# A two-layer hybrid trunk: one per-token sum for each expert layer, experts, first spill block and combine in one block, and changes of the compress and scan stages

**Trace summary.** One profiled execution on the slowest core, in us unless ns is written; L12 is line 12 of the kernel. 1 busy time (PEld: TensorE's weight loads), 2 busy tenths in 40 slices (PEclk: granted clock), 3 DMA queues, 4 the chain that ended last, 5 costly groups with the idle time before them and its releaser, 6 DMA issues. The chain is left out here.

```text
span 3565.3 us, 34088 instructions
## 1 busy us (share of the span) xinstructions
PE 3267.0 (92%) x11305; PEld 1711.2 (48%) x11305; DVE 1184.3 (33%) x2527; ACT 669.7 (19%) x1238; POOL 657.9 (18%) x867
## 2 busy tenths in 40 slices
PE   8999987799999999999999598589899999999976
PEld 4445443754447544444444245544464444444432
DVE  0013334765444422222121374912363221222114
ACT  1012443176401111111111022110010111111100
POOL 0011324011100022222222016600001222222210
PEclk9999998599998999999999799799999999999988
DMA  3011302000212399999997533031116999999964
GB/s 120 24 44 64 134 1 57 4 1 1 84 65 87 130 340 343 348 346 338 348 345 262 190 84 65 30 119 48 71 46 236 345 344 343 351 339 333 344 209 154
DMA packets 165791, 636.06 MB, mean 178 GB/s; under 512 B 44916, under 2 KB 60084, under 8 KB 115380
## 3 DMA queue, kind: packets, MB, share of 16 engines
q1 hardware_dynamic: 126996, 529.47, 39.7%
q0 software_dynamic: 38688, 105.19, 11.2%
HBM read 564.32 MB, written 105.91 MB: 188 GB/s over the span
## 5 line engine op out<-in xcount | busy, mean ns | idle before, releaser
L1649 PE MATMUL m1e_ps_gu<-m_w,m1e_xT 128*128 128x512 f32 x1024 | 462.6, 595 | 1.2 <-DMA m_w<-in_l_w_up 0.9
L1649 PE MATMUL m0e_ps_gu<-m_w,m0e_xT 128*128 128x512 f32 x1024 | 462.5, 595 | 1.0 <-DMA m_w<-in_l_w_up 0.8
L1649 PEld LDWEIGHTS m1e_ps_gu<-m_w,m1e_xT 128*128 128x128 f32 x1024 | 185.8, 191 | 187.8 <-issue 186.7
L1649 PEld LDWEIGHTS m0e_ps_gu<-m_w,m0e_xT 128*128 128x128 f32 x1024 | 185.8, 191 | 187.8 <-issue 185.7
L1248 POOL DMA_INDIRECT m_work<-h,m_idx x128 | 133.4, 1042 | 663.7 <-DVE m_idx L1245 631.5
L1672 PE MATMUL m0e_ps_y<-m_w,m0e_aT 128*128 128x512 f32 x512 | 230.2, 592 | 1.0 <-DVE m0e_aT L1749 1.0
L1672 PE MATMUL m1e_ps_y<-m_w,m1e_aT 128*128 128x512 f32 x512 | 230.2, 592 | 1.0 <-DVE m1e_aT L1749 1.0
L298 PE MATMUL proj_ps_mm<-proj_w,proj_xT 128*128 128x512 f32 (+1 forms) x512 | 198.8, 544 | 0.0
L1672 PEld LDWEIGHTS m1e_ps_y<-m_w,m1e_aT 128*128 128x128 f32 x512 | 97.2, 190 | 123.1 <-issue 123.1
L1672 PEld LDWEIGHTS m0e_ps_y<-m_w,m0e_aT 128*128 128x128 f32 x512 | 97.2, 190 | 123.1 <-issue 123.1
L298 PEld LDWEIGHTS proj_ps_mm<-proj_w,proj_xT 128*128 128x128 f32 x512 | 95.6, 190 | 90.3 <-issue 85.1
(11 more groups left out here) (526 smaller groups left out, 4760.6 us busy)
## 6 DMA issues: line engine op xcount, KB each, us to landing
m_w<-in_l_w_gate SPq DMA_DIRECT2D x129, 1024.0 KB, 8.3
m_w<-in_l_w_up SPq DMA_DIRECT2D x129, 1024.0 KB, 17.8
m_w<-in_l_w_down SPq DMA_DIRECT2D x129, 1024.0 KB, 22.2
sums<-sb_zeros SPq DMA_DIRECT2D x32, 512.0 KB, 5.7
m_w<-sums SPq DMA_DIRECT2D x32, 512.0 KB, 11.9
proj_w<-in_l_w_in SPq DMA_DIRECT2D x5, 2048.0 KB, 8.1
h<-m0h_acc SPq DMA_DIRECT2D x16, 512.0 KB, 2.7
ao_xr<-in_x SPq DMA_DIRECT2D x8, 512.0 KB, 4.0
```

What stands on the lines that cost most here:

```text
L1649: x = pe.matmul(ps_gu[:, s % 2, :], xT[:, s % 2, c, :], M.gu(s, c), start=(c == 0), stop=(c == KC - 1))
```

**Timings so far.**

| what | value |
|---|---|
| time, median of 3 | 3572.17 us (3566.75 to 3580.99) |
| time of the profiled execution | 3567.09 us |
| span of its profile | 3565.3 us |
| busy: TensorE, VectorE, ScalarE, GpSimd | 3267.0, 1184.3, 669.7, 657.9 us |
| granted TensorE clock, mean of the span | 0.949 of full speed |
| GLU products of the output stage (line 2589), 256 matrix instructions | 110.3 us |
| last expert of layer 1: start of its last products, scatter issued | 3446.04 us, 3451.36 us |
| spill block of layer 1: gather issued, its transposes, its scatter issued | 3463.66, 3472.06, 3492.91 us |
| GpSimd: tick (line 1606) to start of its scatter, and the issue of one scatter (line 1253) | 0.70 us, 1.56 to 1.59 us |
| combine of layer 1: first load issued, first product, TensorE from tile to tile | 3504.91, 3509.87, 5.15 us |
| one scan step, from one start of VectorE's first product to the next | 13.0 us |

**Reference program.**

```python
def hybrid_attention_mixer(x, ...):
    ...
    kc_blk = (kc_tok[:, :, cmp_idx] + cmp_pos_k).reshape(B, G, n_cmp, CMP_LEN * d)
    vc_blk = (vc_tok[:, :, cmp_idx] + cmp_pos_v).reshape(B, G, n_cmp, CMP_LEN * d)
    k_cmp = jax.nn.gelu(kc_blk @ cmp_k_w1) @ cmp_k_w2
    v_cmp = jax.nn.gelu(vc_blk @ cmp_v_w1) @ cmp_v_w2
    ...
        p_c = masked_softmax(s_c, cmp_end[None, :] <= t[:, None])
        imp = jnp.einsum('bgrqn,nm->bgqm', p_c, overlap)
        ...
        _, sel = lax.top_k(imp, n_top)
...
def s5_mixer(x, ...):
    ...
    y = lax.map(scan_one, u).reshape(B, S, D_MODEL)
    y = jax.nn.gelu(y).astype(x.dtype)
    y = y * jax.nn.sigmoid(y @ w_glu)
    return y @ w_out
...
def moe_ffn(x, ...):
    ...
    def expert_block(args):
        tok, g, e = args
        h = xf[tok]
        a = jax.nn.silu(h @ w_gate[e]) * (h @ w_up[e])
        return (a @ w_down[e]) * g[:, None].astype(x.dtype)
    y_blk = lax.map(expert_block, (buf_tok.reshape(n_blocks, MOE_BLOCK),
                                   buf_g.reshape(n_blocks, MOE_BLOCK), blk_e))
    routed = jnp.zeros_like(xf).at[buf_tok].add(y_blk.reshape(n_rows, D))
    shared = (jax.nn.silu(xf @ sh_gate) * (xf @ sh_up)) @ sh_down
    return (routed + shared).reshape(B, S, D)
...
    for layer in range(DEPTH):
        ...
        h = layer_norm(DN_ALPHA * h + mixed, *norm1[layer])
        h = layer_norm(DN_ALPHA * h + moe_ffn(h, *moe_params[layer]), *norm2[layer])
```

**Modification.** Each layer has one per-token sum in memory, so each scatter waits until the one before it has landed. The experts, the first spill block and the combine are one block with one program for each engine; the first spill block's tokens are gathered ahead of the last four scatters, and its weights are loaded when slot 0 is free, both whether or not a block has spilled. Further spill blocks stay in the loops. The combine adds two terms and not three. The position sums of the compress stage are made on GpSimd inside the stick-breaking stage, where their weights for keys are loaded too; in the compress stage GpSimd sums the heads and VectorE has one multiplication less. The scan stage has one buffer where it had two, transposes its result itself, and does 4 of the 16 parts of the GLU product, whose weights are loaded during the scan. The output stage does the other 12 and then the output product.

```diff
+class CompressHead:
+
+
+    def __init__(self, nc, ctx):
+        m = Stage(nc, ctx, "ch")
+        self.kpos = ctx.enter_context(nc.sbuf_tensor("ch_kpos", [P, 2, 2, 16, NCMP], F32, side="right"))
+        self.w1k = ctx.enter_context(nc.sbuf_tensor("ch_w1k", [P, 16, 256], F32, side="right"))
+        self.pos = ctx.enter_context(nc.sbuf_tensor("ch_pos", [P, 2, 16], F32, side="right"))
+        self.pos_in, self.w1k_in, self.kpos_done = m.sem("pos_in"), m.sem("w1k_in"), m.sem("kpos_done")
+
+    def add_pos(self, eng, keep, kind, part):
+        odd, g, late = part // 4, part // 2 % 2, part % 2
+        h = slice(odd * HD, (odd + 1) * HD)
+        src = keep["kcT"] if kind == 0 else keep["vcT"]
+        v = src[h, g, :].rearrange("p (n r) -> p r n", r=16)[:, odd::2, :]
+        return eng.tensor_tensor(self.kpos[h, kind, g, 8 * late:8 * late + 8, :], v[:, :, late:late + NCMP],
+                                 self.pos[h, kind, 8 * late:8 * late + 8].unsqueeze(2).to_broadcast([HD, 8, NCMP]), ALU.add)
...
+            for i, pp in enumerate((pos_k, pos_v)):
+                with nc.allow_non_contiguous_dma(reason="2048 elements"):
+                    sp.dma_start(head.pos[:, i, :], pp.rearrange("(i two) d -> (two d) i", two=2)).then_inc(head.pos_in, 16)
+            sp.dma_start(head.w1k[:, :, :], k_w1.rearrange("(i p) f -> p i f", p=P)).then_inc(head.w1k_in, 16)
...
+                if n % 3 == 2:
+                    k = n // 3
+                    if k == 0:
+                        pool.wait_ge(head.pos_in, 32)
+                    pool.wait_ge(later_done, n + 1)
+                    head.add_pos(pool, keep, k // 8, k % 8).then_inc(head.kpos_done, 1)
+                    pool.wait_ge(head.kpos_done, k + 1)
...
+            pool.memset(psum4[:, :, :, :], 0.0).then_inc(zeroed, 1)
+            pool.wait_ge(zeroed, 1)
+            for i in range(NT):
+                p = p_[:, i % 2, :, :].rearrange("p (g r) n -> p g r n", g=2)
+                pool.wait_ge(p_done, i + 1)
+                if i:
+                    pool.wait_ge(heads_added, i)
+                pool.tensor_tensor(pairs[:, :, :, :], p[:, :, 0:2, :], p[:, :, 2:4, :], ALU.add).then_inc(paired, 1)
+                pool.wait_ge(paired, i + 1)
+                pool.tensor_tensor(psum4[:, i % 2, :, 1:NCMP + 1], pairs[:, :, 0, :], pairs[:, :, 1, :], ALU.add).then_inc(heads_added, 1)
...
+                if kind:
+                    pe.wait_ge(w1v_in, 16)
+                else:
+                    pe.wait_ge(head.w1k_in, 16)
+                    pe.wait_ge(head.kpos_done, 16)
...
-            dve.wait_ge(pos_in, 32)
-            add_pos(dve, 0, kpos_k)
...
-                then(dve.tensor_tensor(e, e, wide(st[:, 2, :]), ALU.mult))
                 if i >= 2:
                     dve.wait_ge(t_done, i - 1)
-                dve.tensor_tensor(p, e, mcmp[:, i, 1, :].unsqueeze(1).to_broadcast([P, 8, NCMP]), ALU.mult).then_inc(p_done, 1)
+                dve.scalar_tensor_tensor(out=p, in0=e, scalar=mcmp[:, i, 1, 0:1], in1=wide(st[:, 2, :]), op0=ALU.mult, op1=ALU.mult).then_inc(p_done, 1)
                 if i + 1 < NT:
                     shift(i + 1)
-                dve.wait_ge(p_done, i + 1)
-                then(dve.tensor_reduce(psum4[:, :, 1:NCMP + 1], p.rearrange("p (g r) n -> p g n r", g=2), AX, ALU.add))
-
-                base = psum4[:, :, :]
+                if i:
+                    gated(i - 1)
+                dve.wait_ge(heads_added, i + 1)
...
-    def scatter(self, pool, which, idx, rows):
-        return pool.indirect_dma_start(out=self.sums[which], out_offset=bass.IndirectOffsetOnAxis(ap=idx, axis=0), in_=rows, in_offset=None,
+    def scatter(self, pool, idx, rows):
+        return pool.indirect_dma_start(out=self.sums, out_offset=bass.IndirectOffsetOnAxis(ap=idx, axis=0), in_=rows, in_offset=None,
                                        bounds_check=S - 1, oob_is_err=False, compute_op=ALU.add)
...
+def spill_programs(nc, ctx, M, h, ps, xT, sil, a_, aT, experts_mm, experts_act, experts_dve):
+
+
+    m = Stage(nc, ctx, M.name + "s")
+    xg = m.sb("xg", [P, D + NE])
+    idx = m.sb("idx", [P, 1], I32)
+    yo = m.sb("yo", [P, D])
+    tick = m.sb("tick", [1, 1])
+    last = m.sb("last", [1, 2])
+    ps_x, ps_gu, ps_a, ps_y = ps[:, 0:2, :], ps[:, 2, :], ps[:, 4, :], ps[:, 5:7, :]
+    (w_in, idx_done, gathered, xt_mm, x_done, gu_done, sil_done, a_done, at_mm, at_done, y_mm, y_done, stored) = (m.sem(n) for n in
+        "w_in idx_done gathered xt_mm x_done gu_done sil_done a_done at_mm at_done y_mm y_done stored".split())
+    ticked, xg_zero, done = m.sem("ticked"), m.sem("xg_zero"), m.sem("done")
+
+    def blocks(eng, body):
+        n = eng.value_load(M.spill[0:1, 0:1], min_val=0, max_val=NSPILL)
+        with eng.If(0 < n):
+            body(0)
+        with eng.Fori(0, NSPILL // 6) as six:
+            with eng.If(six * 6 + 1 < n):
+                with eng.Fori(0, 6) as b:
+                    with eng.If(six * 6 + b + 1 < n):
+                        body(six * 6 + b + 1)
+
+    def is_first(b):
+        return isinstance(b, int)
+
+    def load(sp, b):
+        e = sp.value_load(M.spill[0:1, 1:2] if is_first(b) else M.spill[0:1, bass.ds(b + 1, 1)], min_val=0, max_val=NE - 1)
+        for k, w in enumerate((M.w_gate, M.w_up, M.w_down)):
+            sp.dma_start(M.w[:, 0, k, :], M.rows(w, e)).then_inc(w_in, 16)
+
+    def sync(sp):
+        def body(b):
+            if not is_first(b):
+                sp.wait_ge(y_mm, b)
+                load(sp, b)
+        sp.wait_ge(experts_mm, NE - TURN + 1)
+        load(sp, 0)
+        blocks(sp, body)
+
+    def gather(pool):
+        pool.indirect_dma_start(out=xg[:, :], out_offset=None, in_=h,
+                                in_offset=bass.IndirectOffsetOnAxis(ap=idx[:, 0:1], axis=0),
+                                bounds_check=S - 1, oob_is_err=False).then_inc(gathered, 16)
+
+    def early_gpsimd(pool):
+        pool.memset(tick[:, :], 0.0).then_inc(ticked, 1)
+        pool.memset(xg[:, :], 0.0).then_inc(xg_zero, 1)
+
+    def gather_first(pool):
+        pool.wait_ge(xg_zero, 1)
+        pool.wait_ge(idx_done, 1)
+        gather(pool)
+
+    def gpsimd(pool):
+        def body(b):
+            if not is_first(b):
+                pool.wait_ge(idx_done, b + 1)
+                pool.wait_ge(xt_mm, b)
+                pool.wait_ge(a_done, b)
+                pool.wait_ge(ticked, b * 2 - 1)
+                pool.tensor_tensor(tick[:, :], M.slot_tok[0:1, 0:1], M.slot_tok[0:1, 0:1], ALU.add).then_inc(ticked, 1)
+                gather(pool)
+            pool.wait_ge(y_done, b + 1)
+            if not is_first(b):
+                pool.wait_ge(ticked, b * 2)
+                pool.tensor_tensor(tick[:, :], M.slot_tok[0:1, 0:1], M.slot_tok[0:1, 0:1], ALU.add).then_inc(ticked, 1)
+            M.scatter(pool, idx[:, 0:1], yo[:, :]).then_inc(stored, 16)
+        blocks(pool, body)
+
+    def tensor(pe):
+        def body(b):
+            pe.wait_ge(gathered, (b + 1) * 16)
+            for c in range(KC):
+                x = pe.transpose(ps_x[:, c // 4, (c % 4) * P:(c % 4 + 1) * P], xg[:, c:D:KC], M.ident[:, :])
+            x.then_inc(xt_mm, 1)
+            pe.wait_ge(x_done, b + 1)
+            pe.wait_ge(w_in, (b + 1) * 48)
+            for c in range(KC):
+                x = pe.matmul(ps_gu, xT[:, c, :], M.gu(0, c), start=(c == 0), stop=(c == KC - 1))
+            x.then_inc(gu_done, 1)
+            pe.wait_ge(a_done, b + 1)
+            for c in range(2):
+                x = pe.transpose(ps_a[:, c * P:(c + 1) * P], a_[:, c::2], M.ident[:, :])
+            x.then_inc(at_mm, 1)
+            pe.wait_ge(at_done, b + 1)
+            for half in range(2):
+                for c in range(2):
+                    x = pe.matmul(ps_y[:, half, :], aT[:, c, :], M.down(0)[:, c, half * 512:(half + 1) * 512], start=(c == 0), stop=(c == 1))
+            x.then_inc(y_mm, 1)
+        pe.wait_ge(experts_act, NE)
+        pe.wait_ge(experts_dve, NE)
+        blocks(pe, body)
+
+    def scalar(act):
+        def body(b):
+            act.wait_ge(gu_done, b + 1)
+            act.activation(sil, ps_gu[:, 0:FH], ACT.Silu).then_inc(sil_done, 1)
+        blocks(act, body)
+
+    def index(dve, b):
+        col = slice(NE, NE + 1) if is_first(b) else bass.ds(b + NE, 1)
+        dve.tensor_scalar(idx[:, :], M.slot_tok[:, col], 1.0, None, ALU.mult).then_inc(idx_done, 1)
+
+    def index_first(dve):
+        index(dve, 0)
+
+    def vector(dve):
+        def body(b):
+            if not is_first(b):
+                index(dve, b)
+            dve.wait_ge(xt_mm, b + 1)
+            dve.tensor_copy(xT.rearrange("p (a c) t -> p a (c t)", c=4), ps_x).then_inc(x_done, 1)
+            dve.wait_ge(sil_done, b + 1)
+            e = dve.value_load(M.spill[0:1, 1:2] if is_first(b) else M.spill[0:1, bass.ds(b + 1, 1)], min_val=0, max_val=NE - 1)
```

(203 more changed lines are left out.)

438 lines of the change are left out of this document (132 added, 306 removed).

**Estimate beforehand.** TensorE was taken to bound the kernel, busy 3267 of 3565 us. Compress 23, layer 0's wait 8, layer 1's spill 27, combines 16 and scan 27 made 101 us, so 3471 us, 8 times in 10 within 3440 to 3525.

**Effect.** Run time went down by 3.3%.

The kernel after takes 3454.36 us (median of 4, 3451.89 to 3455.78) against 3571.81 us (median of 4): ratio 0.9668, 95% interval 0.9647 to 0.9688, so 117 us less where 101 us had been forecast. The profiled execution took 3451.89 us, with a span of 3450.1 us. TensorE is busy for 3227.6 us of it. The rest of the span fell from 298 to 223 us, and its busy time by 39 us.

A forecast was written before the change was run, and what follows sets the result against it.

The forecast's parts named there:

- The terms of the two expert layers: Behind the experts: 8 us at layer 0's wait, 27 us for layer 1's spilled block, 8 us a layer in the combines.
- the scan's term for lost time: Scan: 12 us allowed as lost because only one buffer is kept.
- Compress: Compress stage: 17 us back from the wait for the position sum, 6 more from the shorter VectorE chain per tile.
- Layer 0, no spilled block: Layer 0 behind the experts: 8 us back at the wait before the combine, 8 us in the combine.
- Layer 1, one spilled block: Layer 1 behind the experts: 21 us for the gather, 6 for warmer matmuls and shorter way out, 8 in the combine.
- warmer products and the way out: Layer 1's spill block: warmer matmuls and a shorter way out give 6 us back.
- The gather's term: Layer 1's spill block no longer waits 22.3 us for its gather: 21 us back.
- Scan: Scan: 27.6 us of GLU products and 11.6 us of transposes move into TensorE's gaps, 12 us lost: 27 us back.
- The count of 12.5 us of TensorE's work a step: Scan: with the moved work TensorE needs 12.5 of VectorE's 13.0 us a step.
- The strongest other side: Experts: scatters chained at 13.0 us a turn cost about 200 us, kernel about 3670 us; slower given 0.08.

**Why the prediction was right, and which of its terms were not.**

**The main cause.** TensorE bounded the kernel, and the change took away waits of it, put work into one that stayed, and left one of three terms out of the combine. Three parts of the kernel carry 110.6 of the 115 us between the traces: 45.8 us behind the experts of both layers, from two changes, the experts, first spill block and combine joined in one block (with this alone the kernel went from 3566.9 to 3528.0 us, and these stretches were 36 us shorter) and one sum in place of two (alone: 3570.6 to 3553.1 us, and 14 us); 36.8 us from products and transpositions moved into the gaps of the scan; and 28 us from the compress stage's inputs made ready one stage earlier and its shorter chain (alone: 3566.9 to 3542.4 us).

The forecast of 101 us met the 115 us with errors both ways: the compress stage gave 5 us more than its term, the scan 10 us more, layer 1's spill block and combine 5 us less, and 4.6 us came in stretches that the sum did not have, no more than they differ from kernel to kernel. The terms of the two expert layers and of the compress stage name the waits that did shrink; the scan's term for lost time was wrong by nearly all of its 12 us. That the total came as near as it did is in part luck, since one miss offset another.

**Compress: right, and sized low.** The forecast was 17 us for the wait on the position sum and 6 us for the shorter VectorE chain; 20.4 and 7.6 us came. The value weights were thought to be awaited for some us longer; they land 9.2 us after their issue, and only 1.7 us of that is a wait. How much of the 7.6 us is the multiplication taken from VectorE and how much the sum of the heads given to GpSimd, no run separates.

**Layer 0, no spilled block: right.** The forecast was 8 us at the wait and 8 us in the combine, 16 us; 16.0 us came. From the last expert's last product to the combine's first it was 25.6 us and is 16.2 us, 9.4 us; from there to the state-space input it was 59.4 us and is 6.6 us less. TensorE is done with its part of the combine sooner, but the input then waits 22.3 us for its tokens where it waited 15.7 us. In joined blocks with two sums the first of these is 13.6 us: the drain of the chain, in which the last scatters run one behind the other, costs 2.6 us.

**Layer 1, one spilled block: somewhat less than forecast, wrong in one term.** The forecast was 21 us for the gather, 6 us for warmer products and the way out, and 8 us in the combine, 35 us; 29.8 us came. The gather's term was right: from the last expert's result to the spill block's transpositions it was 21.6 us and is 1.8 us. The combine, from its first load to the end, gave 9.2 us (60.4 to 51.2 us). The block's products got slower and not faster, which is the step that missed. Its 16 gate and up instructions took 8.72 us and take 10.19 us, its 8 down instructions took 3.70 us and take 5.40 us. These are they in the kernel after (ns shortest, median, longest; first and last start), and then the same gate and up instructions in the kernel before with joined blocks alone, where the group took 7.13 us:

```profile
L1653 PE MATMUL m1e_ps<-m_w,m1e_xT x16: 592/604/1219, 3369.4 to 3379.0; 128*128 128x512 f32 x16
L1662 PE MATMUL m1e_ps<-m_w,m1e_aT x8: 592/782/1207, 3382.3 to 3387.1; 128*128 128x512 f32 x8
```

```profile
L1627 PE MATMUL m1e_ps<-m_w,m1e_xT x16: 592/592/697, 3439.6 to 3446.1; 128*128 128x512 f32 x16
```

In the kernel after the granted clock was 0.72 of full speed from 3370 to 3380 us, though TensorE had stood still for 2.6 us ahead of the block and not for 22 us; with joined blocks alone it was 1.00 from 3442 to 3452 us. The length of the wait ahead of the block does not decide it. With joined blocks alone, and with joined blocks and two sums in the kernel after, TensorE stood still for the same 1.75 us, and the gate and up instructions took 7.13 and 9.92 us:

```profile
3437.10 1.15 PE L1622 MATMUL m1e_ps<-m1h_ident,m1s_xg 128*128 128x128 f32 x8 [1.75 <-DVE m1e_yo L1984]
3439.57 7.13 PE L1627 MATMUL m1e_ps<-m_w,m1e_xT 128*128 128x512 f32 x16 [1.32 <-DVE m1e_xT L1660]
```

```profile
3363.50 1.15 PE L1648 MATMUL m1e_ps<-m1h_ident,m1s_xg 128*128 128x128 f32 x8 [1.75 <-DVE m1e_yo L2010]
3365.96 9.92 PE L1653 MATMUL m1e_ps<-m_w,m1e_xT 128*128 128x512 f32 x16 [1.32 <-DVE m1e_xT L1686]
```

Over all eight profiles they took 8.69, 8.72 and 10.11 us in the three kernels with 22 to 25 us of standing still, and 7.13, 8.65, 9.92, 9.95 and 10.19 us in the five with 1.75 or 2.6 us. So the shorter wait brought no warmer products that could be counted on, and what decides the clock here is open. The way out did shorten, from 7.6 to 4.6 us between the landing of the last scatter and the combine's first load.

**Scan: right in kind, one term mis-sized.** The forecast was 27.6 us of products and 11.6 us of transpositions moved into TensorE's gaps, less 12 us lost because one buffer stands where two stood: 27 us. It measured 36.8 us. The lost part was 0.4 us: from the first end product to the start of the last step's state products 107.6 us before, 108.0 us after. The count of 12.5 us of TensorE's work a step fits durations at a low granted clock: in the kernel before a step took about 7.5 us of them (3.45, 1.97 and 2.05 us, with a granted clock of 0.76 in the scan), and the products and transpositions moved in add 4.9 us. After, a step's instructions take 10.9 us (2.06, 1.98, 1.04, 1.88, 1.95 and 1.97 us) beside VectorE's 13.0 us:

```profile
2244.41 2.06 PE L2537 MATMUL sc_ps_y<-sb__out_of,sc_st 64*128 64x128 f32 x32 [1.17 <-DVE sc_st L2629]
2246.39 1.98 PE L2553 MATMUL glu_ps_z<-ss_e_y,m1h_low 128*128 128x512 f32 x4
2248.22 1.04 PE L2545 MATMUL sc_ps_y<-ss_ident,sc_y 128*128 128x128 f32 x8
2249.09 1.88 PE L2553 MATMUL glu_ps_z<-ss_e_y,m1h_low 128*128 128x512 f32 x4
2250.81 1.95 PE L2527 MATMUL sc_ps_y<-sc_ins,sb__uT 128*128 128x128 f32 x16
2252.68 1.97 PE L2517 MATMUL sc_ps_e<-sb__uT,sb__into 128*64 128x128 f32 x32
2257.42 2.06 PE L2537 MATMUL sc_ps_y<-sb__out_of,sc_st 64*128 64x128 f32 x32 [2.77 <-DVE sc_st L2629]
```

The higher clock (0.88 in the scan, 0.76 before) is not what saved the steps. With the four parts of the GLU product taken out of the scan again the clock was 0.79 and the scan 0.8 us longer. TensorE waits for VectorE's state in 8 steps before, in 7 after and in 5 of that kernel; where it does not, a step is up to about a microsecond longer and the next one shorter. How much of the 12 us allowed for one buffer would have come with a slower clock and the four parts both in the scan, no run shows. The transpositions gave less than their 11.6 us: from the last state product to the first GLU product of the output stage it was 19.0 us and is 12.7 us, 6.3 us, because the last step's own transpositions, its 3.4 us of products and a 2.7 us wait for the first sigmoid stand there. The GLU and output products took 222.7 us and take 191.9 us: the 27.6 us moved, and 3.2 us from pauses between halves that fell away, 2.8 us of it TensorE's waits for the gated result. So 30.8 + 6.3 - 0.4 us, the 36.8 us but for rounding.

**The strongest other side, a chain of scatters slower than TensorE: it did not come.** The prediction priced it at about 200 us: 10.7 us to land, 0.7 us for the tick and 1.56 us of issuing, one after another for 128 experts. That counts the issuing twice, as the time to landing runs from the start of the issue: the last expert's scatter of layer 1 was issued from 3369.97 to 3371.53 us, landed 5.9 us after the start of the issue, and its waiter runs at 3375.97 us. Without it a turn is 10.7 + 0.7 = 11.4 us, TensorE's own pace. GpSimd does wait for the landing now, 488.5 us in layer 0 in 63 of the turns:

```profile
POOL m0e_back_tick L1849 <- DMA sums<-m0e_yo,m0e_to: 488.5, 63, 9.3
POOL m1e_back_tick L1849 <- DMA sums<-m1e_yo,m1e_to: 480.3, 62, 9.0
```

In the kernel before it waited about as long for the result of ScalarE or VectorE, as the scatter before the last, for which it had to wait there, had landed by then. The experts of both layers are 1.8 to 1.9 us shorter after, not longer. And the latency gives way. With 1.1 us put between each landing and the next issue the median latency fell from 10.5 to 9.4 us, the turns stayed at 11.4 us, and the kernel was not slower (3439.6 us). A fixed latency of 10.6 us, 0.7 us for the tick and the 1.1 us put in make 12.4 us a turn against TensorE's 11.4 us, over 128 experts an estimated 130 us. The prediction said that part of the latency is the gather queued ahead; the run shows that the latency shrinks when the issue comes later, and leaves open how much of it belongs to the gather and how much to the weights' loads.

**What to carry to other kernels.**

A wait chained on a latency that was measured in a saturated stretch need not be priced at that latency: here a later issue landed as much sooner, and 5 to 7 us of lag cost nothing with four buffers. Where the lag would begin to cost was not measured. Count from the same point, too: a time to landing that runs from the start of the issue holds the issue in it. A gap of the bounding engine that another engine's recurrence sets is the place for independent products, and one buffer was enough there with 10.9 us of the engine's own work beside a recurrence of 13.0 us. The ends of blocks cost most where the next block's first loads and gathers depend on nothing in the last: joining gave 24.8 us in the layer with a spilled block and still 11.1 us in the one without. Do not count on a warmer clock from a shorter wait; the same products took 7.1 and 9.9 us behind the same 1.75 us.
